# Layer 0's front stage: norms by sums in columns, spread back by TensorE

## What was changed

The sum of squares of a recurrence tile is taken with the squares as stationary operand and two columns of ones as moving one, so that each token's sum lands on its own partition: 12 columns (6 chunks of 128 tokens, two columns each) in bank 7. Root and reciprocal then run on 128x12. TensorE spreads the column back: the column, broadcast along the free dimension as the stationary operand, times the identity gives a row on all partitions, in banks 2 and 3, and VectorE multiplies the tile by it from PSUM. The key heads do likewise with a column per 64-wide half (`krows`), a copy that repeats each column 64 times, and a spread into bank 7, the context half together with the transpose of the value tile (`first`), the latent half by itself (`spread`). The filler matmuls (`hold`) of the stage are placed anew. The rotary embedding of the keys moves from item 29 + 6e to 30 + 6e. The diff, cut to its core:

```diff
+        cols = sb("cols", [P, 2, 2 * NCH])
...
-            if 6 <= at < 22:
-                return "norm", at - 6
-            if 26 <= at <= 48:
+            if 6 <= at < 22 and at % 2 == 0:
+                return "sums", (at - 6) // 2
+            if 26 <= at <= 49:
                 e, r = (at - 26) // 6, (at - 26) % 6
-                return (("rows", e), ("head", 2 * e), ("head", 2 * e + 1), ("turn", 2 * e), ("turn", 2 * e + 1), None)[r]
+                return (("rows", e), None, ("krows", e), ("first", e), ("spread", e), ("turn", e))[r]
...
+        def columns(kind, i):
+
+            return cols[:, i % 2, :]
+
+        def spread_row(m):
+
+            return ps[:, 2, 0:CTX], ps[:, 3, 0:LAT]
...
-            item_beats = {13: 3, 17: 4, 25: 9}
-            event_beats = {6: 4, 10: 6, 14: 9, 18: 9, 40: 8, 44: 4, 46: 8}
-            turn_beats = {36: 15, 42: 15, 48: 15, 52: 13, 54: 10}
+            event_beats = {40: 4, 44: 4, 46: 4}
+            turn_beats = {52: 13, 54: 10}
...
-                hold(pe, item_beats.get(at, 0), 2)
...
+                if kind == "first":
+                    pe.wait_ge(s["front_read"], 2 * (12 + 3 * i + 2) + 1)
+                    for t in range(CTX // P):
+                        pe.transpose(ps[:, 7, CTX + t * P:CTX + (t + 1) * P], dv_raw[0][:, t * P:(t + 1) * P], ident)
+                    pe.wait_ge(s["column_scale"], column_no["krows", i] + 1)
+                    for t in range(CTX // P):
+                        mm = pe.matmul(ps[:, 7, t * P:(t + 1) * P], head_column(i, t), ident, start=True, stop=True)
+                    mm.then_inc(s["front_post"], 1)
+                    return
+                if kind == "spread":
+                    pe.wait_ge(s["column_scale"], column_no["krows", i] + 1)
+                    for t in range(LAT // P):
+                        mm = pe.matmul(ps[:, 7, t * P:(t + 1) * P], head_column(i, CTX // P + t), ident, start=True, stop=True)
...
-                if kind == "rows":
-                    for t in range(NCH):
-                        mm = pe.matmul(ps[:, 7, 2 * t:2 * t + 2], fsq[:, 0, t * P:(t + 1) * P],
-                                       bo64.rearrange("p (m c) -> p m c", m=2)[:, :, 0], start=True, stop=True)
-                else:
-                    c0, cn = BOTH[i % 2]
-                    r = (i // 2) % 2 if kind == "norm" else 1
-                    mm = pe.matmul(ps[:, 7, 0:cn], bo64 if kind == "head" else ones, fsq[:, r, c0:c0 + cn], start=True, stop=True)
+                r = dict(sums=i % 2, rows=0, krows=1)[kind]
+                pick = ones[:, 0:2] if kind == "sums" else bo64.rearrange("p (m c) -> p m c", m=2)[:, :, 0]
+                for t in range(NCH):
+                    mm = pe.matmul(ps[:, 7, 2 * t:2 * t + 2], fsq[:, r, t * P:(t + 1) * P], pick, start=True, stop=True)
...
+            def head_column(e, t):
+                return froot[:, t * P:(t + 1) * P]
+
+            def norm_spread(m):
+                pe.wait_ge(s["column_scale"], column_no["sums", m] + 1)
+                if m:
+                    pe.wait_ge(s["front_normed"], m)
+                for t in range(NCH):
+                    dst = ps[:, 2, t * P:(t + 1) * P] if t < 2 else ps[:, 3, (t - 2) * P:(t - 1) * P]
+                    mm = pe.matmul(dst, columns("sums", m)[:, 2 * t:2 * t + 1].to_broadcast([P, P]), ident, start=True, stop=True)
+                mm.then_inc(s["column_spread"], 1)
...
+                if 6 <= at < 22 and at % 2:
+                    norm_spread((at - 6) // 2)
...
-                at = normed_no[kind, i]
-                if at >= 2:
-                    act.wait_ge(s["front_normed"], at - 1)
-                scale = dict(norm=1.0, head=1.0 / 64)[kind]
-                act.activation(froot[:, c0:c0 + cn], ps[:, 7, 0:cn], ACT.Sqrt, bias=eps_ap, scale=scale).then_inc(s["front_post_read"], 1)
+                scale = dict(sums=1.0, krows=1.0 / 64)[kind]
+                act.activation(columns(kind, i), ps[:, 7, 0:12], ACT.Sqrt, bias=eps_ap, scale=scale).then_inc(s["front_post_read"], 1)
...
-            def finish(kind, i):
-                h = i % 2
+            def q_rows(i):
+                dve.wait_ge(s["front_post_read"], front_no["rows", i] + 1)
+                dve_link(dve, n, dve.reciprocal(q_roots, q_roots))
+                dve_link(dve, n, dve.tensor_scalar(q_scale(i).rearrange("p t m -> p (t m)"), q_roots, -1.0, None, ALU.mult))
+
+            def invert(kind, i):
+                dve.wait_ge(s["front_post_read"], front_no[kind, i] + 1)
+                ins = dve.reciprocal(columns(kind, i), columns(kind, i))
+                if kind == "krows":
+                    if i:
+                        dve.wait_ge(s["front_post"], front_no["spread", i - 1] + 1)
+                    dve_link(dve, n, ins)
+                    ins = dve.tensor_copy(froot.rearrange("p (c f) -> p c f", f=64), columns(kind, i).unsqueeze(2).to_broadcast([P, 2 * NCH, 64]))
+                ins.then_inc(s["column_scale"], 1)
+
+            def norm_scale(m):
+                dve.wait_ge(s["column_spread"], m + 1)
+                for h, row in enumerate(spread_row(m)):
+                    dst = gd_piece(m, h)
+                    ins = dve.scalar_tensor_tensor(dst, dst, P ** -0.5 if m < 4 else 1.0, row, ALU.mult, ALU.mult)
+                ins.then_inc(s["front_normed"], 1)
+
+            def head_scale(e, h):
                 c0, cn = BOTH[h]
-                dve.wait_ge(s["front_post_read"], front_no[kind, i] + 1)
-                if kind == "rows":
-                    dve_link(dve, n, dve.reciprocal(q_roots, q_roots))
-                    dve_link(dve, n, dve.tensor_scalar(q_scale(i).rearrange("p t m -> p (t m)"), q_roots, -1.0, None, ALU.mult))
-                    return
-                r = froot[:, c0:c0 + cn]
-                dve_link(dve, n, dve.reciprocal(r, r))
-                if kind == "norm":
-                    dst, weight = gd_piece(i // 2, h), P ** -0.5 if i < 8 else 1.0
-                else:
-                    dst, weight = dk[(i // 2) % 2][:, c0:c0 + cn], v("diff_gain", 1)
-                dve.scalar_tensor_tensor(dst, dst, weight, r, ALU.mult, ALU.mult).then_inc(s["front_normed"], 1)
+                dst = dk[e % 2][:, c0:c0 + cn]
+                return dve.scalar_tensor_tensor(dst, dst, v("diff_gain", 1), ps[:, 7, 0:cn], ALU.mult, ALU.mult)
+
+            def finish_spread(e):
+                dve.wait_ge(s["front_post"], front_no["spread", e] + 1)
+                head_scale(e, 1).then_inc(s["front_post_read"], 1)
...
+            def finish_first(e):
+                dve.wait_ge(s["front_post"], front_no["first", e] + 1)
                 if e >= 2:
                     dve.wait_ge(s["diff_out"], 6 * (e - 1))
-                w = BOTH[h][1]
-                dve.tensor_copy(dv[e % 2][:, 2 * h:2 * h + w // P], ps[:, 7, 0:w].rearrange("p (t f) -> p t f", f=P)).then_inc(s["front_post_read"], 1)
+                dve.tensor_copy(dv[e % 2][:, 0:2], ps[:, 7, CTX:2 * CTX].rearrange("p (t f) -> p t f", f=P))
+                head_scale(e, 0).then_inc(s["front_post_read"], 1)
...
+                if now and now[0] == "first":
+                    finish_first(now[1])
+                if now and now[0] == "spread":
+                    finish_spread(now[1])
...
+                if 8 <= at < 24 and at % 2 == 0:
+                    norm_scale((at - 8) // 2)
...
-                if late and late[0] != "turn":
-                    finish(*late)
+                if now and now[0] == "krows":
+                    invert(*now)
+                if late and late[0] == "rows":
+                    q_rows(late[1])
...
-                if 29 <= at < 48 and (at - 29) % 6 == 0:
-                    rope("dk", (at - 29) // 6)
+                if 30 <= at < 49 and (at - 30) % 6 == 0:
+                    rope("dk", (at - 30) // 6)
...
+                if now and now[0] == "sums":
+                    invert(*now)
...
```

More of the change, by code:

```diff
@@ L195, in build @@
                  "sums_ready", "rows_scaled", "open_mod", "scaled_ready", "modulated", "entry_hi", "gate_scaled", "shift_hi", "head_scaled", "swapped",
-                 "front_done", "front_read", "front_post", "front_post_read", "front_square", "front_normed", "front_roped",
+                 "front_done", "front_read", "front_post", "front_post_read", "front_square", "front_normed", "column_scale", "column_spread", "front_roped",
                  "diff_half", "diff_scores", "diff_top", "diff_exp", "diff_p", "diff_turned", "diff_copied", "diff_out", "diff_taken", "diff_squared", "diff_root", "diff_scaled", "phase_done", "act_chain", "dve_chain", "pool_chain", "setup_ready", "small_hi", "small_parts", "gates_rows", "gates_staged",
@@ L1526, in build @@
             front_no["sub", i_] = len(front_no)
-        normed_no = {}
+        column_no = {}
         for e_ in front_no:
-            if e_[0] in ("norm", "head"):
-                normed_no[e_] = len(normed_no)
```

(80 more changed lines are left out.)

## The program it belongs to

```python
# recurrence: after a short convolution and silu, q and k of each 128-wide head and token
q = q * rsqrt(sum(q * q, -1) + 1e-6) * 128 ** -0.5
k = k * rsqrt(sum(k * k, -1) + 1e-6)
# attention: q and k of each 64-wide half head and token, then rotary embedding and softmax
k = k * rsqrt(mean(k * k, -1) + 1e-6) * gain
```

## Baseline

| | |
|---|---|
| time, median of three runs | 3544.72 us (3538.12 to 3548.51) |
| the profiled execution: its span | 3539.2 us |
| TensorE busy (share of the span) | 3437.4 us (97%) |
| VectorE busy | 1623.9 us (46%) |
| ScalarE busy | 1194.6 us (34%) |
| GpSimd busy | 1163.1 us (33%) |
| granted TensorE clock, 40 slices of the span | 0.9 or more in each |

### Its profile

How to read it: one execution, slowest core, us unless ns; L and a number is a source line. 1 busy time by engine, 2 the same in 40 slices (tenths; PEclk the granted TensorE clock), 3 DMA queues, 4 the chain that set the end, 5 groups by cost and what they waited for, 6 DMA issues and landing times.

```text
span 3539.2 us, 60716 instructions
## 1 busy us (share of the span) xinstructions
PE 3437.4 (97%) x24370; PEld 2994.4 (85%) x24370; DVE 1623.9 (46%) x2800; ACT 1194.6 (34%) x1860; POOL 1163.1 (33%) x805
## 2 busy tenths in 40 slices
PE   8999989999999999999999999999999999999998
PEld 6777788888788888788888889879999998778887
DVE  6966645555211222776741244556312445563121
ACT  4544433333111111454431233354212333542122
POOL 1221122212232233222354453224544532245453
PEclk9999999999999999999999999999999999999999
DMA  6310000002323421111222222112222221123232
GB/s 233 114 66 31 32 2 2 14 30 107 148 91 114 157 68 63 48 43 48 73 94 96 95 97 76 49 43 75 93 89 89 95 76 47 46 78 96 94 99 91
DMA packets 65449, 274.70 MB, mean 78 GB/s; under 512 B 9840, under 2 KB 10992, under 8 KB 62064
## 3 DMA queue, kind: packets, MB, share of 16 engines
q1 hardware_dynamic: 61280, 268.53, 22.2%
q10 hardware_dynamic: 3984, 3.53, 0.3%
HBM read 269.93 MB, written 2.10 MB: 77 GB/s over the span
## 4 chain that ended last, share of the span: by engine, by line
issue 51%; PE 22%; POOL 18%; DVE 6%; ACT 1%; POOLq 0%; PEld 0%; PEldq 0%; DVEq 0%; ACTq 0%
POOL w_lo L386 18%; PE ps L403 10%; PE ps L1556 3%; DVE arena L1844 1%; DVE arena L1830 1%; PE ps L502 1%; PE ps L2085 1%; PE ps L2093 1%; PE ps L2101 1%; PE ps L1639 1%; DVE arena L1900 0%; PE ps L1617 0%; POOLq L381 0%; PE ps L1627 0%; DVE arena L1849 0%
## 5 line engine op out<-in xcount | busy, mean ns | idle before, releaser
L386 POOL TENSOR_TENSOR w_lo<-raw,w_hi 128x512 fp32r<-128x512 f32 (+1 forms) x760 | 1101.7, 1471 | 2144.2 <-ACT w_hi L326 2144.2
L326 ACT CAST w_hi<-raw 128x1024 fp32r<-128x1024 f32 (+1 forms) x380 | 419.8, 1105 | 1585.9 <-PE ps L403 1263.3
L403 PE MATMUL ps<-act_hi,w_hi 128*128 128x512 f32 (+2 forms) x2048 | 578.7, 337 | 9.3 <-POOL w_lo L386 3.7
L403 PE MATMUL ps<-act_lo,w_hi 128*128 128x512 f32 (+2 forms) x2048 | 577.2, 336 | 0.0
L403 PE MATMUL ps<-act_hi,w_lo 128*128 128x512 f32 (+2 forms) x2048 | 576.6, 336 | 0.0
L403 PEld LDWEIGHTS ps<-act_hi,w_hi 128*128 128x128 f32 x2048 | 359.9, 188 | 63.8 <-issue 23.5
L403 PEld LDWEIGHTS ps<-act_hi,w_lo 128*128 128x128 f32 x2048 | 362.2, 188 | 42.2
L403 PEld LDWEIGHTS ps<-act_lo,w_hi 128*128 128x128 f32 x2048 | 362.0, 188 | 40.9
L403 PE MATMUL ps<-ff_hi,w_hi 128*128 128x512 f32 (+2 forms) x1056 | 297.0, 335 | 0.0
L403 PE MATMUL ps<-ff_lo,w_hi 128*128 128x512 f32 (+2 forms) x1056 | 297.0, 335 | 0.0
L403 PE MATMUL ps<-ff_hi,w_lo 128*128 128x512 f32 (+2 forms) x1056 | 296.9, 335 | 0.0
(11 more groups left out here) (489 smaller groups left out, 6084.9 us busy)
## 6 DMA issues: line engine op xcount, KB each, us to landing
raw<-in_gu SPq DMA_DIRECT2D x176, 512.0 KB, 3.4
arena<-in_ada SPq DMA_DIRECT2D x24, 2048.0 KB, 7.8
raw<-in_dn SPq DMA_DIRECT2D x64, 704.0 KB, 4.0
raw<-in_in SPq DMA_DIRECT2D x56, 512.0 KB, 3.5
raw<-in_even_in SPq DMA_DIRECT2D x28, 512.0 KB, 3.5
raw<-in_odd_in SPq DMA_DIRECT2D x24, 512.0 KB, 3.4
raw<-in_out SPq DMA_DIRECT2D x16, 512.0 KB, 3.5
raw<-in_even_out SPq DMA_DIRECT2D x8, 512.0 KB, 3.5
```

Source lines behind the costliest of these rows:

```text
L326: act.copy(w_hi[:, j, 0:cols], raw[:, j, 0:cols]).then_inc(s["hi_ready"], 1)
L386: ins = pool.tensor_tensor(w_lo[:, j, c], raw[:, j, c], w_hi[:, j, c].bitcast(F32), ALU.subtract)
L403: mm = pe.matmul(ps[:, 2 * j + b, 0:cn], wt[:, j, w], acts[:, k, c0:c0 + cn], start=(k == 0 and wt is w_hi and acts is hi), stop=(k == kt ...
```

## On the chip

Run time went up by 0.64%.

The change made the kernel slower: 3567.31 us (median of six runs, 3558.66 to 3574.72) against 3546.89 us, a ratio of 1.0064 with a 95% interval of 1.0052 to 1.0077, that is some 23 us (the two medians lie 20 us apart).

What follows compares the result with a forecast made beforehand. VectorE was taken to bound the recurrence tiles' normalisation before the change, TensorE after it. Gains of 4 to 5 us there and 8 us in the attention part summed to 13 us off 3544.7: 3532 us, range 3521 to 3542.

Steps and rivals of the forecast that it cites:

- TensorE's own added work in the heads: Attention part: the sums of four heads grow by 5.4 us of TensorE time, set against the dropped fillers.
- The recurrence part: Recurrence tiles' normalisation: VectorE stops being the limit, TensorE becomes it; only its idle time, 4 to 5 us, is gained.
- the new sums and spreads: Recurrence tiles: about 1.35 us more TensorE work per tile, 11 us in all, against 10.6 us from 44 dropped fillers.
- The attention part: Layer 0's attention part: fewer fillers against larger sums, 7 us less, plus a shorter VectorE chain; counted as 8 us.
- the 53 dropped fillers: Attention part: leaving out 53 filler matmuls was booked as 12.8 us less for TensorE.
- a shorter chain: Attention part: VectorE loses 5.1 us of reciprocals per head against some 1.3 us, shortening the chain the fillers covered.
- The other side: Front stage: gaps from dropped fillers add 30 us at half clock, losing 15 us against 13 won; end near 3547 us.

## Looking back

### Why the prediction was wrong

The main cause of the slower time: the spread of the keys takes an item more, and with it the keys' rotary embedding moved from two items ahead of a head's first scores to one. TensorE then stood still for VectorE, 2.0, 4.4 and 4.4 us at three heads, where before no wait between items 28 and 55 (of the stage's 56) was over 1.2 us, and each of the long waits was followed by matmuls at half clock (24 us in all, of 51 us between those items). Exchanging the order of a head's two spreads alone, which puts the embedding back an item and leaves TensorE's work as it is, brought the changed kernel from 1.0064 to 1.0024 of the time before, 14 of 23 us; with 37 filler matmuls in the other waits as well it stood at 1.0011 (0.9998 to 1.0023). Of what the exchange leaves, 4 to 6 us are TensorE's own added work in the heads, which the forecast had (5.4 us).

The recurrence part, forecast at 4 to 5 us less. Right in its mechanism, and cancelled at its start. VectorE stopped being the limit (39.44 to 20.03 us of 40), the new sums and spreads took about what the dropped fillers gave back, and from item 8 to item 28 the changed kernel took 119.8 us where 125.0 were taken. But the first sums wait 1.54 us for the squares of both halves, where the old sum by ones of the first half needed only its own, and some half clock follows (0.99 granted from 60 to 215 us, 1.00 before): the way from item 6 to item 8 took 15.3 us instead of 11.5. With this half of the change alone the kernel measured 0.9995 of the time before (0.9981 to 1.0008). The forecast had left out the start.

The attention part, forecast at 8 us less. This is the step that failed, in sign: it took 25 us more in the profiled executions. It booked the 53 dropped fillers, 12.8 us, as time saved; left out of the kernel before, and nothing else changed, they saved nothing (1.0002, 0.9987 to 1.0017), as the waits that they stood in opened by 9 us and 10 us more ran at half clock. And it counted VectorE's work, 5.1 us of reciprocals a head against 1.3, and called that a shorter chain. Work did fall, and where nothing else was late the wait got shorter: at items 36, 42 and 48 TensorE waits 1.8 us each in the changed kernel, and 4.0 us in the kernel before without those fillers. But the chain that sets the time there is the one that brings the next head's keys to its first scores, and that had become longer by a spread of its own and an item. The move of the embedding stood in the diff, and was given no price. A smaller loss is of the same kind: the keys' sums need the squares of both halves before their first pass, and wait 5.1 us over four heads, with the exchange too, against 1.4 us before.

The other side, forecast as half clock from the dropped fillers, with 30 us of it and an end near 3547 us. The clock was a large part of it, but its cause was misnamed: without those 53 fillers alone half clock rose by 10 us only. In the changed kernel it rose by some 45 us (0.98 to 0.90 of 285 us), because its waits are longer. The exchange, which takes the three longest waits down from 10.8 to 3.1 us, halved it; and fillers put into the waits, with no wait removed, took the clock to 0.97 and returned 11 us of 23. The two returns, 14 by the earlier keys and 11 by fillers, overlap and do not add: fillers keep the clock up that the long waits let fall, and without the long waits there is less to keep.

With the fillers in the waits, half clock between items 28 and 55 fell from 51 to 17 us. The Trainium skill (TensorE: Matmul & The Clock Gate, section HAM oscillation — how this bites in real kernels) prices time at half clock at half its length, an estimate of 17 us for those 34. The trace agrees: the fillers added 18.8 us and took the place of 16.0 us of waits, and the stretch became 13.8 us shorter, 0.4 us off that sum (the timed runs returned 11 us).

### What to carry to other kernels

Before counting what an engine saves, find the last thing that the next stage needs and count the steps to it: a sum in columns trades a long reciprocal for a hand-over more to TensorE and back, and that hand-over was paid here where the result then came late (2.0 to 4.4 us a head). When a trace names a wait, ask what would end next if that one were gone; moving the named release ahead only let the scores wait for the keys instead. A filler matmul that stands in a wait is no time to be saved: look at what the wait and the clock do without it (12.8 us of fillers left out, nothing gained). After a change of order the fillers have to be placed by the new waits.

### What the runs showed of the hardware

VectorE's convolution steps got faster although nothing of them changed. Their lines of before and after (durations min/median/max):

```profile
L1830 DVE SCALAR_TENSOR_TENSOR arena<-arena,vec x48: 1000/1021/1941, 61.8 to 198.8; 128x770 f32<-128x770 f32 x48
```

```profile
L1853 DVE SCALAR_TENSOR_TENSOR arena<-arena,vec x48: 1000/1021/1023, 63.4 to 199.0; 128x770 f32<-128x770 f32 x48
```

Before, 16 of the 48 took 1.91 to 1.94 us, all of them while GpSimd was splitting a weight block; after, they ran at other times and none met it. That is 15 us which the forecast of VectorE did not have. Each of the 16 began while a GpSimd operation ran; eight more, already running when one began, overlapped it for 0.2 to 0.5 us and kept their length. The rotary embedding lost by the same: its last addition took 0.69 us in each of its eight runs before, but 1.63 us in the three late ones of the changed kernel, each beside GpSimd's operations, as here after 353.58 us (GpSimd's timeline):

```profile
353.58 3.31 POOL L387 TENSOR_TENSOR w_lo<-raw,w_hi 128x512 fp32r<-128x512 f32 x2 [17.00 <-ACT w_hi L327]
```

With the exchanged spreads all eight took 0.69 us again. In VectorE's timeline what TensorE waits for is that addition or follows it at once, so some 0.9 us of each late wait was this collision by the timeline; no run takes it away alone. The Trainium skill (SBUF — State Buffer, section Who interferes with whom) says that a VectorE operation with both inputs in SBUF contends with GpSimd's reads; the rows agree, at 1.9 and 2.4 times the duration.
